# Stick-breaking scores through the queries instead of projected keys, with two more raw slots and two raw units in odd rounds of the up projection

### What does this kernel compute?

```python
p = rmsnorm(x, mix_norm_g) @ w_in          # sq, sk, sv are 512 columns of w_in each
qh = heads(sq) * 128 ** -0.5               # (heads, t, 128)
kh = heads(sk)
z = einsum('bhtd,bhsd->bhts', qh, kh)
mask = key_pos < t_pos
log_rest = where(mask, log_sigmoid(-z), 0.0)
R = reverse cumulative sum of log_rest over later keys
A = where(mask, exp(log_sigmoid(z) + R), 0.0)
yd = einsum('bhts,bhsd->bhtd', A, vh)
...
merged = sum over the 4 mixers of sigmoid(gates) * (y @ w_lift)
x = x + merged @ w_out
h = causal_conv3(rmsnorm(x, ffn_norm_g) @ w_up) + conv_b
x = x + (silu(h[:, :2816]) * h[:, 2816:]) @ w_down
```

### What was edited?

The stick-breaking keys are no longer projected. In slot 8 the transposed key weights of each head (4 units named qk, used raw in f32) are multiplied with the queries, 8 f32 matmuls of 128x128 by 66 columns for each head; ACT and DVE split the result into qp_hi and qp_lo. In slot 9 the scores come from the token array: for each of 4 key blocks, 8 depth blocks in 3 fp32r matmuls, 128x128 by 264 columns (4 heads of 66). The key's root scale is applied when the scores are copied out. In slot 10 the suffix sums of all heads are formed with 10 f32 matmuls of 264 columns. Logs and exponentials run over all four heads at once. Windows 8 to 11, with their splits, are gone; the stream has the same number of units. The 8 extra raw slots open when the scores are done. Two more raw slots (LAST_ROOM) open once value unit 7 is used, for units from lift 2 on. In odd rounds of the up projection unit 1 is used raw, beside unit 3, and so isn't split.

The diff, cut to its core:

```diff
@@ -51,8 +51,10 @@
 N_CONST = K_PAIR + NSMALL
-X0, B0, AK0, DK0 = 0, 4, 6, 8
-WINDOWS, SLOTS = 12, 15
+X0, B0, AK0 = 0, 4, 6
+WINDOWS, SLOTS = 8, 15
+D_QUERY, D_SCORE, D_SUM = 8, 9, 10
@@ -72,7 +74,7 @@
-RING, EXTRA, SPARE, EARLY, LATE, PARTS, DOWN_PARTS = 5, 8, 4, 4, 4, 5, 4
+RING, EXTRA, SPARE, EARLY, LATE, LAST_ROOM, PARTS, DOWN_PARTS = 5, 8, 4, 4, 4, 2, 5, 4
 DOWN_LAG, DOWN_AHEAD = 3, 1
@@ -90,7 +92,7 @@
 def slot_units(s):
-    return batch_units(s) + ([("win", s + 1)] if s + 1 < WINDOWS else []) + ([("value", n) for n in range(4)] if s == 13 else [])
+    return batch_units(s) + ([("win", s + 1)] if s + 1 < WINDOWS else []) + ([("value", n) for n in range(4)] if s == 13 else []) + ([("qk", h) for h in range(D_HEADS)] if s == D_QUERY else [])
 def up_units(t):
@@ -130,7 +132,7 @@
-WHOLE = [u for u in ORDER if u[0] in ("lift", "out") and u[-1] % 2 or u[0] == "up" and u[-1] == 3 or u[0] == "down" and u[1] >= NFF - 2 or u[0] == "value"]
+WHOLE = [u for u in ORDER if u[0] in ("lift", "out") and u[-1] % 2 or u[0] == "up" and (u[-1] == 3 or u[-1] == 1 and u[1] % 2) or u[0] == "down" and u[1] >= NFF - 2 or u[0] in ("value", "qk")]
 SPLITS = [u for u in ORDER if u not in WHOLE]
@@ -152,7 +154,7 @@
         PART_BEFORE[u] = ring[n - size] if n >= size else None
-LAST_WINDOW, LAST_BATCH = UNIT[("win", WINDOWS - 1)], UNIT[batch_units(BATCHES - 1)[-1]]
+PAST_SCORES, LAST_BATCH = UNIT[batch_units(D_SUM)[0]], UNIT[batch_units(BATCHES - 1)[-1]]
 SPARE_TO = UNIT[("up", 0, 0)]
@@ -165,10 +167,11 @@
     last = {r: (-RING - PARTS, 0) for r in range(RING)}
-    last.update({RING + r: (LAST_WINDOW, 0) for r in range(EXTRA)})
+    last.update({RING + r: (PAST_SCORES, 0) for r in range(EXTRA)})
     last.update({RING + EXTRA + r: (LAST_BATCH, 0) for r in range(SPARE)})
     last.update({EARLY_0 + r: (-RING - PARTS, 0) for r in range(EARLY)})
     last.update({EARLY_0 + EARLY + r: (LATE_FROM, 0) for r in range(LATE)})
+    last.update({EARLY_0 + EARLY + LATE + r: (UNIT[("lift", 2, 0)], 0) for r in range(LAST_ROOM)})
     def comes_free(r):
...
@@ -378,6 +386,8 @@
     assert CB_ROOM + EARLY * 4096 <= m.at
+    raw_last = nc.alloc_sbuf_tensor_at("raw_last", [P, LAST_ROOM, 1024], F32, offset=TOK_END)
+    assert TOK_END + LAST_ROOM * 4096 <= KEYS
     raw_late = nc.alloc_sbuf_tensor_at("raw_late", [P, NB, D], F32, offset=KEYS)
...
@@ -486,6 +498,9 @@
                     sp.wait_ge(*low_made(before))
+            elif RING_SLOT[n] >= EARLY_0 + EARLY + LATE:
+                sp.wait_ge(S["split_used"], USED[("value", 7)])
             elif RING_SLOT[n] >= EARLY_0 + EARLY:
@@ -495,7 +510,7 @@
             elif RING <= RING_SLOT[n] < RING + EXTRA:
-                sp.wait_ge(S["split_used"], USED[ORDER[LAST_WINDOW]])
+                sp.wait_ge(S["d_scores"], NB)
             dst, sem, _ = raw_of(u)
...
@@ -592,9 +607,10 @@
             for j in range(NB):
-                ins = pe.matmul(ps[:, 0:SC], keys[:, j, k * P:k * P + P], weights[:, :, j * OWN:j * OWN + OWN],
+                ins = pe.matmul(ps[:, 0:SC], keys[:, j, k * P:k * P + P], weights[:, :, j * OWN:j * OWN + OWN] if x == "a" else weights[:, j, :],
                                 start=(j == 0), stop=(j == NB - 1))
@@ -735,27 +751,40 @@
                 ins.then_inc(S["c_sum"], 1)
-            if 10 <= s < 10 + D_HEADS:
-                q = s - 10
-                ps = ps_of(f"d_score{q}")
-                pe.wait_ge(S["d_soft"], q + 1)
-                pe.matmul(ps[:, 0:SC], neg_tri, d_sp[:, q, :], start=False, stop=False, skip_group_check=True)
-                for j in range(1, NB):
-                    ins = pe.matmul(ps[:, 0:SC - j * OWN], neg_ones, d_sp[:, q, j * OWN:SC], start=False,
-                                    stop=(j == NB - 1), skip_group_check=True)
-                ins.then_inc(S["d_suffix"], 1)
-            if 9 <= s < 9 + D_HEADS:
-                q = s - 9
-                ps = take(f"d_score{q}")
+            if s == D_QUERY:
                 pe.wait_ge(*read(f"turned{B_DQ}"))
-                pe.wait_ge(*read(f"win{DK0 + q}"))
+                for i in range(D_HEADS):
+                    w = arrived(("qk", i))
+                    for e in range(2):
+                        ps = take(f"qk{2 * i + e}")
+                        for k in range(4):
+                            ins = pe.matmul(ps[:, k * OWN:k * OWN + OWN], w[:, (4 * e + k) * P:(4 * e + k) * P + P], dq[:, i, :],
+                                            start=True, stop=True)
+                        if e == 0:
+                            ins.then_inc(S["qk"], 1)
+                    ins.then_inc(S["split_used"], 1)
+            if s == D_SCORE:
+                pe.wait_ge(*read(f"qk{2 * D_HEADS - 2}"))
+                pe.wait_ge(*read(f"qk{2 * D_HEADS - 1}"))
                 for j in range(NB):
-                    ins = pe.matmul(ps[:, j * OWN:j * OWN + OWN], dk[:, q, j * P:j * P + P], dq[:, q, :],
-                                    start=(j == 0), stop=(j == NB - 1), skip_group_check=True)
-                ins.then_inc(S["d_scores"], 1)
+                    ps = take(f"d_score{j}")
+                    c = slice(j * P, j * P + P)
+                    for k in range(KD):
+                        for q, (x, w) in enumerate(((xn_hi, qp_hi), (xn_hi, qp_lo), (xn_lo, qp_hi))):
+                            ins = pe.matmul(ps[:, 0:SC], x[:, k, c], w[:, k, :], start=(k == 0 and q == 0),
+                                            stop=(k == KD - 1 and q == 2))
+                    ins.then_inc(S["d_scores"], 1)
+            if s == D_SUM:
+                pe.wait_ge(S["d_soft"], 1)
+                for j in reversed(range(NB)):
+                    ps = take(f"d_sum{j}")
+                    ins = pe.matmul(ps[:, 0:SC], neg_tri, d_sp[:, j, :], start=True, stop=(j == NB - 1))
+                    for i in range(j + 1, NB):
+                        ins = pe.matmul(ps[:, 0:SC], neg_ones, d_sp[:, i, :], start=False, stop=(i == NB - 1))
+                    ins.then_inc(S["d_suffix"], 1)
             if s == 11:
...
@@ -819,8 +848,8 @@
             pe.wait_ge(*read(f"x1_turn{q // 2}"))
-            if q == 3:
-                whole_rows(ps, ("up", t, q), x1_whole, False, True)
+            if ("up", t, q) in WHOLE:
+                whole_rows(ps, ("up", t, q), x1_whole[:, q - 1:q + 1], False, q == 3)
             else:
@@ -1086,18 +1115,32 @@
                 rstd(rs_c[:], "c_sum", OWN, 4 * P).then_inc(S["c_rstd"], 1)
-            if 10 <= s < 10 + D_HEADS:
-                q = s - 10
-                act.wait_ge(*read(f"d_score{q}"))
+            if s in (D_QUERY, D_SCORE, D_SUM):
+                hi_until(lead(batch_units(b)[3]))
+            if s == D_QUERY:
+                for n in range(2 * D_HEADS):
+                    i, e = n // 2, n % 2
+                    if e == 0:
+                        act.wait_ge(S["qk"], i + 1)
+                    else:
+                        act.wait_ge(S["split_used"], USED[("qk", i)])
+                    act.activation(qp_hi[:, 4 * e:4 * e + 4, i * OWN:i * OWN + OWN], tiles_of(PLACE[f"qk{n}"][0], 4, OWN),
+                                   ACT.Copy).then_inc(S["qk_hi"], 1)
+            if s == D_SCORE:
                 table(EXP_LN)
-                act.activation(d_w[:, q, :], d_w[:, q, :], ACT.Exp).then_inc(S["d_exp"], 1)
-            if 9 <= s < 9 + D_HEADS:
-                q = s - 9
+                for j in range(NB):
+                    act.wait_ge(S["d_scores"], j + 1)
+                    act.activation(d_s[:, j, :], ps_of(f"d_score{j}")[:, 0:SC], ACT.Copy, scale=r_key[:, 1, j:j + 1])\
+                        .then_inc(freed(f"d_score{j}"), 1)
+                for j in range(NB):
+                    act.wait_ge(*read(f"d_score{j}"))
+                link(act.activation(d_w[:], d_s[:], ACT.Abs))
+                link(act.activation(d_w[:], d_w[:], ACT.Exp, scale=-1.0))
+                act.activation(d_w[:], d_w[:], ACT.Ln, bias=one).then_inc(S["d_log"], 1)
+            if s == D_SUM:
                 table(EXP_LN)
-                act.wait_ge(S["d_scores"], q + 1)
-                link(act.activation(d_w[:, q, :], ps_of(f"d_score{q}")[:, 0:SC], ACT.Abs))
-                link(act.activation(d_w[:, q, :], d_w[:, q, :], ACT.Exp, scale=-1.0))
-                act.activation(d_w[:, q, :], d_w[:, q, :], ACT.Ln, bias=one).then_inc(S["d_log"], 1)
+                act.wait_ge(S["d_arg"], 1)
+                act.activation(d_w[:], d_w[:], ACT.Exp).then_inc(S["d_exp"], 1)
             if s in (11, 12):
@@ -1137,9 +1180,14 @@
             for k in range(4 * e, 4 * e + 4):
-                dst = x1_hi[:, k, :] if k < 6 else x1_whole[:, k - 6, :]
+                dst = x1_hi[:, k, :] if k < 6 else x1_whole[:, k - 4, :]
                 act.activation(dst, ps_of(f"x1_turn{e}")[:, (k % 4) * OWN:(k % 4 + 1) * OWN], ACT.Identity,
                                scale=gain(V_FFN, k)).then_inc(S["x1_hi_made"], 1)
+            if e == 0:
```

(101 more changed lines are left out.)

### What does the profiler show before the change?

How to read it: one execution, slowest core, us unless ns; L and a number is a source line. 1 busy time by engine, 2 the same in 40 slices (tenths; PEclk the granted TensorE clock), 3 DMA queues, 4 the chain that set the end, 5 groups by cost and what they waited for, 6 DMA issues and landing times. The chain is left out here.

```text
span 387.1 us, 4772 instructions; the slowest of 8 cores (383.0 to 387.1 us)
## 1 busy us (share of the span) xinstructions
PE 361.7 (93%) x1707; PEld 242.9 (63%) x1707; DVE 263.9 (68%) x422; ACT 246.8 (64%) x369; POOL 3.0 (1%) x9
## 2 busy tenths in 40 slices
PE   0998699999999999989999999999999999999883
PEld 0765467776677678767787786844445465655460
DVE  2854898799597855487265421468457999999864
ACT  3867857877985535545676564132359998998752
POOL 1000000000000000000000000000010000000000
PEclk9999699999999999999999999999999999999969
DMA  7999579776369577168992996999889999999801
GB/s 226 326 337 340 179 196 276 235 221 216 107 193 289 175 213 220 55 203 287 317 323 67 286 328 225 306 325 336 276 250 292 314 325 335 346 329 315 265 10 27
DMA packets 26567, 95.70 MB, mean 247 GB/s; under 512 B 3022, under 2 KB 3166, under 8 KB 26544
## 3 DMA queue, kind: packets, MB, share of 16 engines
q1 hardware_dynamic: 26080, 94.39, 76.9%
q0 software_dynamic: 320, 0.87, 0.8%
q10 hardware_dynamic: 144, 0.14, 0.1%
HBM read 94.86 MB, written 0.26 MB: 246 GB/s over the span
## 5 line engine op out<-in xcount | busy, mean ns | idle before, releaser
L1234 DVE TENSOR_TENSOR w_lo<-raw,w_hi 128x1024 fp32r<-128x1024 f32 x83 | 99.1, 1220 | 31.7 <-ACT w_hi L912 31.5
L912 ACT ACTIVATE w_hi<-raw 128x1024 fp32r<-128x1024 f32 x83 | 85.9, 1053 | 25.4 <-PE ps_P L577 10.0
L577 PE MATMUL ps_P<-xn_hi,w_hi 128*128 128x512 f32 x96 | 40.9, 426 | 12.3 <-DVE xn_lo L1262 9.8
L550 PE MATMUL ps_O<-w_hi,xo_hi 128*66 128x512 f32 (+1 forms) x120 | 47.6, 396 | 0.0
L550 PE MATMUL ps_O<-w_lo,xo_hi 128*66 128x512 f32 (+1 forms) x120 | 47.2, 393 | 0.0
L550 PE MATMUL ps_O<-w_hi,xo_lo 128*66 128x512 f32 (+1 forms) x120 | 47.1, 392 | 0.0
L577 PE MATMUL ps_P<-xn_hi,w_lo 128*128 128x512 f32 x96 | 39.3, 409 | 0.0
L577 PE MATMUL ps_P<-xn_lo,w_hi 128*128 128x512 f32 x96 | 39.3, 409 | 0.0
L577 PEld LDWEIGHTS ps_P<-xn_hi,w_hi 128*128 128x128 f32 x96 | 19.3, 201 | 18.3 <-issue 11.2
L550 PE MATMUL ps_P<-w_hi,x_hi 128*66 128x512 f32 x66 | 27.7, 420 | 0.4 <-issue 0.3
L1234 DVE TENSOR_TENSOR w_lo<-raw_more,w_hi 128x1024 fp32r<-128x1024 f32 x20 | 24.1, 1216 | 5.5 <-ACT w_hi L912 5.4
(11 more groups left out here) (284 smaller groups left out, 597.4 us busy)
## 6 DMA issues: line engine op xcount, KB each, us to landing
raw<-w_stream SPq DMA_DIRECT2D x93, 512.0 KB, 6.3
raw_more<-w_stream SPq DMA_DIRECT2D x50, 512.0 KB, 10.1
raw_late<-w_stream SPq DMA_DIRECT2D x19, 512.0 KB, 8.7
xw<-x_win SPq DMA_DIRECT2D x4, 512.0 KB, 8.6
raw_early<-w_stream SPq DMA_DIRECT2D x4, 512.0 KB, 18.1
keys<-x_keys SPq DMA_DIRECT2D x4, 512.0 KB, 19.7
raw_spare<-w_stream SPq DMA_DIRECT2D x4, 512.0 KB, 10.6
cst<-consts SPq DMA_DIRECT2D x1, 497.5 KB, 15.6
```

What stands on the lines that cost most here:

```text
L550: ins = pe.matmul(ps[0:x.shape[-1], :], x[:, k0 + k, :], w[:, c], start=(first and k == 0 and q == 0), stop=(last and k == 1 and q == 2))
L577: ins = pe.matmul(ps[:, :], w[:, c], x[:, k, :], start=(k == 0 and q == 0), stop=(k == KD - 1 and q == 2))
L912: act.activation(parts_of(u)[0], place, ACT.Copy).then_inc(S["hi_made"], 1)
L1234: dve.tensor_tensor(parts_of(u)[1], raw_of(u)[0], parts_of(u)[0].bitcast(F32), ALU.subtract)\
```

### How long did it take before?

| what | value |
|---|---|
| median of 3 runs | 389.72 us (389.55 to 391.02) |
| the profiled execution | 388.85 us; span of its slowest core 387.1 us |
| span of the 8 cores | 383.0 to 387.1 us |
| PE busy | 361.7 us (93%) |
| PEld busy | 242.9 us (63%) |
| DVE busy | 263.9 us (68%), of it 99.1 + 24.1 us for w_lo, 1220 ns each |
| ACT busy | 246.8 us (64%), of it 85.9 + 20.7 us for w_hi, 1053 ns each |
| DMA | 95.70 MB, mean 247 GB/s |
| first wait in the chain that ended last | DMA raw_more<-w_stream, 5% of the span |

### Did it help?

Change in run time: +0.64%.

| | before | after |
|---|---|---|
| median in the joint measurement | 390.52 us | 392.99 us |
| ratio to before | | 1.0064 (95% interval 1.0036 to 1.0092) |
| span of the profiled execution, slowest core | 387.1 us | 391.7 us |
| spans of the 8 cores | 383.0 to 387.1 us | 380.7 to 391.7 us |
| mean of the 8 spans | 385.5 us | 386.0 us |

The time rose by 0.64% where a fall of 6 us was forecast. The average core hardly moved; the cores moved apart, from a spread of 4.1 us to one of 11.0 us, and the metric takes the slowest. Single runs of 392.43, 391.75 and 393.86 us show a like spread (9.5 to 12.2 us), with other cores at its ends; the fastest, of 389.99 us, has one of 6.3 us.

The account below looks back on a forecast made before the run. PE was taken to bound slot 8 to the d products, and the stream the MLP rounds. 7.1 us off PE, less 3.5 given back, plus 1 idle and 1.5 from slots, gave 6.1 us less: 383.6 us, range 379.0 to 388.0.

Parts of the forecast that it names:

- The bound in the mixers: From slot 8 to the d products PE is the bound, busy 9.03 of 10 us at 160; net 7.1 us off PE.
- the old scores: Score matmuls taken off PE: 32 f32 records of 66 columns, 3.5 us.
- an idle 1 us gone: In slot 10, PE's idle 1 us should go.
- 1.5 us from the MLP: Two more slots close part of the DMA dip at 260 (share 0.91, up to 1.8 us), saving 1.5 us.
- The new matmuls: On PE, 64 query records of 66 columns add 7.0 us and 96 fp32r matmuls of 264 columns add 11.5 us.
- The rival that was to give 393 us: Score matmuls take 18 us, not 11.5; the ring starves batches 9 and 10 by 3 us more; slower: chance 0.08.
- What is given back: At batch 9, late units and waits for the query product's drains cost PE an estimated 3.5 us.
- the held ring: Four raw qk units sit in the 5-slot ring, so batch 9 reaches PE late; 3.5 us together with drains.
- The rounds of the MLP: The stream bounds these rounds (DMA share 1.00); slots bring 1.5 us, and it hides the raw units' +0.35 us on PE.

### Why was the prediction wrong?

The forecast was 383.6 us (379.0 to 388.0), 6.1 us less than before; measured was 0.64% more, 392.99 against 390.52 us.

**The main cause.** The change puts four raw weight units and a product of 64 short matmul records (66 columns each), which waits for drains of its results, between batches 8 and 9, and PE loses up to 8.5 us there: from the last matmul ahead of this product to the first behind batch 9 it took 24.8 us on the worst core, against 16.3 us with both faults mended. It loses them in two ways. First, TensorE's granted clock falls to half (1.2 GHz) during this query product on seven of eight cores: on the slowest core it was 0.52 from 138 to 148 us. Ahead of the fall PE did matmuls of 66 columns, with one or two short waits for drains between heads (0.51 us idle at the first). Second, the four raw units occupy the 5-slot ring, and the planner lined up three of batch 9's four units in the one slot that was left; on the slowest core DMA stood at a share of 0.13 for those 10 us, and PE then waited 3.85 us for one unit, behind which the clock fell again on the three slowest cores. The stretch took 11.5 us before, 18.8 us on the one core whose clock held, and 24.8 us on the worst. With the slots dealt out in turn, the kernel took 388.45 us against 391.89 us for the kernel before. With the waits of the query product filled by six matmuls that nobody reads, it took 390.46 us. With both it took 384.62 us, 1.8% less than before and about 9.7 us (uncertain by 2.9 us) less than the change as made (its ratio to before is 0.9817, against 1.0064), and the stretch took 16.1 to 16.3 us on every core.

That the clock and the ring are the two causes is shown by these runs. What in the product makes the clock fall is not: the filling took the waits away and split the row of short matmuls at the same time.

The Trainium skill, in "TensorE: Matmul & The Clock Gate", section "A second HAM failure mode: psum-queue depth-cycling", says of another kernel, with 512-column matmuls, that small idle times of PE between groups of matmuls, as it cycles through PSUM banks, make the clock swing between its two levels and cost throughput. This case's trace agrees in kind: the product cycles through two banks and PE sits idle for 0.51 us at the first turn, the clock read 0.50 to 0.52 behind such turns, and with them filled it read 1.00 on all eight cores during the product. One core had the same waits and kept 1.00.

**The bound in the mixers: right.** The forecast said that PE sets the pace there, and that the work taken off PE comes back as time. The last matmul ahead of the query product started at 129.2 to 133.2 us, against 133.8 to 137.0 us before. Behind batch 9 the rest of the kernel took 231.6 to 231.7 us on the five cores without a second fall of the clock, against 237.8 to 239.8 us before; the forecast's terms for that part (two windows and the old scores gone, the new scores added, an idle 1 us gone, 1.5 us from the MLP) come to 5.5 us, and 7.0 us was measured. The idle 1 us, 0.97 us of PE waiting at 164 to 168 us on every core, did go.

**The new matmuls: right.** A 264-column fp32r matmul with a 128x128 weight load was put at 0.12 us, 11.5 us for 96; measured 0.12 us and 11.6 us. The query product was put at 7.0 us without its drains; on the core whose clock held, its 64 records started between 130.4 and 138.9, 8.5 us with the drains. The rival that was to give 393 us had such matmuls wait for a 0.19 us weight load and the ring starve two batches. Its first half didn't come true, the second did in part; that the measured time meets its 393 us is chance.

**What is given back: the step that failed.** The forecast named both the held ring and the drains, and gave them 3.5 us together; it has no term for a fall of the clock, which had read 1.00 at this place on all eight cores before. At full clock and with a ring that deals its slots in turn that size was good: 11.5 us less one window of 5.5 us (24 matmuls at 0.23 us), plus 7.0 and 3.5 us, is 16.5 us for the stretch, and the kernel with both edits needed 16.2 us. As the change was made it needed 18.8 to 24.8 us. The 2.3 us at the low end come from the planner's order, which was not worked out: with the slots dealt in turn, the two cores whose clock held needed 15.9 and 16.4 us. The further 6.0 us, from one core to another in one execution, come mainly from the clock: PE's waits for batch 9 were 4.0 us on the one core and 3.84 us on the other. With the slots dealt in turn, cores with the fall still needed 19.1 to 20.4 us.

**The metric: overlooked.** It is the slowest of eight cores. The mean span went from 385.5 to 386.0 us, the fastest from 383.0 to 380.7 us, the slowest from 387.1 to 391.7 us. A loss that strikes some cores harder in each execution counts in full, a gain on the others not at all. On the slowest core came 2.15 us more at 235 us, where PE waited for ACT behind a late unit of the stream; that wait was seen on single cores of the kernel before too (0.39 to 0.87 us) and on four cores with both edits (0.65 to 1.86 us), and what makes the unit late wasn't traced.

**The rounds of the MLP: right in size, half right in mechanism.** Two more slots were expected to bring 1.5 us, and the raw units nothing. With these two parts alone the kernel took 390.95 us against 391.89 us, ratio 0.9969, a gain of 1.2 us. But the stream was said to bound the rounds. They took 77.1 us on the slowest core before, with 3.7 us of PE waiting for ACT, 3.2 us of it behind a late unit of the stream, and 74.2 us after, with no such wait on any core, while the DMA share from 320 to 340 us stayed at 1.00 before and 0.99 after. Without that wait PE paces them, so the stream was only just the bound.

### What carries over to other kernels?

A change that takes PE work away can also lower its clock: count not only the columns, but look for a run of short matmuls with drains between them, and put long matmuls in between where it is possible. When units that are held whole join a short ring, work out slot by slot what the next units wait for, above all if a planner ranks slots by a rule made for other units, and look at what stands ahead of their split on ACT. Read all cores, not the mean: a spread that grows from 4 to 11 us is itself the finding.

### What did the runs show of the hardware that wasn't expected?

- Added work can save time: six fp32r matmuls of 512 columns whose result nobody reads, 1.4 us at 0.23 us each, kept the granted clock at 1.00 during the query product and took the ratio to the kernel before from 1.0064 to 0.9978, about 3.4 us (uncertain by 1.7 us). The product took 8.8 us with them, and 10.9 to 12.3 us without them on the cores where the clock fell.
- The same instructions at the same place meet the fall of the clock on some cores and not on others: in one execution the clock from 138 to 148 us was 0.52 on one core and 1.00 on another, which had the same waits in the product, and the slowest and the fastest core changed from run to run.
- The short matmuls alone are not enough for a fall: the 64 records of 66 columns for the first value product started within 7.0 us in a row in the kernel before, and the clock in the stretch from 210 to 220 us was 1.00. What the query product has beside them is the waits. On core 2 of the changed kernel the product started at 130.38, and a single wait of 0.51 us lay ahead of the fall of the clock. That the waits alone do it was not isolated, since the filling removed them and added long matmuls at once.

Core 2 of the changed kernel, on PE, and two stretches of it:

```profile
132.89 10.06 PE L762 MATMUL ps_P<-dq,raw 128*128 128x66 f32 x48 [0.51 <-DVE qp_lo L1536]
...
132.00:134.00 2.00, 1.49 (x12) 1.38 (x11) 1.18 (x3) 0.39 (x1) 0.00 (x0) 0.84 0.29 86
134.00:136.00 2.00, 2.00 (x11) 2.00 (x11) 0.43 (x1) 0.39 (x1) 0.00 (x0) 0.50 0.92 356
```
